# Last four residuals accumulated by transfers, later squares, sample states one tile sooner

**Trace summary.** One profiled execution on the slowest core, in us unless ns is written; L12 is line 12 of the kernel. 1 busy time (PEld: TensorE's weight loads), 2 busy tenths in 40 slices (PEclk: granted clock), 3 DMA queues, 4 the chain that ended last, 5 costly groups with the idle time before them and its releaser, 6 DMA issues.

```text
span 1037.7 us, 16183 instructions; the slowest of 8 cores (1025.4 to 1037.7 us)
## 1 busy us (share of the span) xinstructions
PE 866.7 (84%) x5244; PEld 423.0 (41%) x5244; DVE 554.6 (53%) x1000; ACT 429.3 (41%) x720; POOL 273.9 (26%) x388
## 2 busy tenths in 40 slices
PE   0455888888887989983786999999999899999994
PEld 0322544444444444441333444444446354444441
DVE  0151676676978577762463432776244754366622
ACT  3113676676677565541122332443232423243301
POOL 5121443544434454640020123010410103300001
PEclk9986898898999999997897899999998999999997
DMA  9999974155453356699979624200341201420024
GB/s 198 161 179 159 158 149 82 42 122 123 102 140 89 91 149 174 160 178 200 208 150 167 120 55 109 62 21 1 83 121 36 36 1 41 105 62 1 2 61 102
DMA packets 71282, 108.94 MB, mean 105 GB/s; under 512 B 10128, under 2 KB 50720, under 8 KB 71200
## 3 DMA queue, kind: packets, MB, share of 16 engines
q0 software_dynamic: 39440, 53.22, 34.8%
q1 hardware_dynamic: 31760, 54.68, 16.5%
HBM read 124.60 MB, written 21.82 MB: 141 GB/s over the span
## 4 chain that ended last, share of the span: by engine, by line
PE 53%; DMA 15%; DVE 12%; issue 8%; ACT 5%; POOL 4%; another core or an unknown queue 2%; DVEq 1%; SPq 0%; ACTq 0%; POOLq 0%
PE ps L803 13%; PE ps L777 11%; PE ps L781 11%; PE ps L563 4%; DMA sb_wada<-w_ada 4%; DMA sb_s_S<-st_ret 4%; PE ps L667 3%; DMA o_rets<-sb_s_S 3%; DMA sb_xr<-xp 2%; DMA sb_xt<-x_scr 2%; DVE sb_ac L1463 1%; PE ps L743 1%; ACT sb_ac L1055 1%; DVE sb_aT L1473 1%
## 5 line engine op out<-in xcount | busy, mean ns | idle before, releaser
L781 PE MATMUL ps<-sb_hT,sb_wg 128*128 128x512 bf16 x704 | 168.7, 383 | 19.1 <-DVE sb_aT L1473 17.7
L1463 DVE SCALAR_TENSOR_TENSOR sb_ac<-ps,sb_vfm,sb_ac 128x511 f32<-128x511 f32 (+1 forms) x176 | 131.9, 749 | 77.7 <-ACT sb_ac L1055 61.6
L777 PE MATMUL ps<-sb_hT,sb_wc 128*128 128x512 bf16 x704 | 171.6, 388 | 1.4 <-DMA sb_wg<-w_upg 1.4
L563 PE MATMUL ps<-sb_win,sb_hT 128*128 128x512 bf16 x512 | 128.2, 406 | 12.6 <-DMA sb_win<-w_in 6.7
L1054 ACT ACTIVATE sb_ucar<-ps 128x2 f32<-128x2 f32 x88 | 15.1, 172 | 254.0 <-PE ps L777 253.8
L781 PEld LDWEIGHTS ps<-sb_hT,sb_wg 128*128 128x128 bf16 x704 | 64.7, 98 | 117.1 <-issue 51.0
L777 PEld LDWEIGHTS ps<-sb_hT,sb_wc 128*128 128x128 bf16 x704 | 69.7, 100 | 86.2 <-issue 7.8
L803 PE MATMUL ps<-sb_wdn_hi,sb_aT 128*128 128x512 bf16 x448 | 101.9, 379 | 0.0
L1643 POOL TENSOR_TENSOR sb_h<-sb_xt,sb_sh_row 128x1024 bf16<-128x1024 f32 x28 | 68.6, 2450 | 61.6 <-DVE sb_xt L1168 61.2
L563 PEld LDWEIGHTS ps<-sb_win,sb_hT 128*128 128x128 bf16 x512 | 50.7, 103 | 80.1 <-issue 34.3
L1498 DVE TENSOR_TENSOR sb_yt<-ps,sb_gate_f 128x512 f32<-128x512 f32 x32 | 21.8, 690 | 113.0 <-PE ps L803 62.5
(11 more groups left out here) (248 smaller groups left out, 1259.2 us busy)
## 6 DMA issues: line engine op xcount, KB each, us to landing
sb_wada<-w_ada POOLq DMA_DIRECT2D x12, 1024.0 KB, 24.1
sb_tab<-c_rope SPq DMA_DIRECT2D x16, 512.0 KB, 6.4
sb_xt<-x_scr SPq DMA_DIRECT2D x16, 512.0 KB, 4.5
sb_yt<-x_scr POOLq DMA_DIRECT2D x16, 512.0 KB, 5.9
yp<-sb_yt SPq DMA_DIRECT2D x16, 512.0 KB, 5.1
sb_xt<-xp SPq DMA_DIRECT2D x12, 512.0 KB, 4.9
sb_win<-w_in POOLq DMA_DIRECT2D x6, 1024.0 KB, 61.9
sb_x1t<-xp POOLq DMA_DIRECT2D x12, 512.0 KB, 6.2
```

What stands on the lines that cost most here:

```text
L563: i = e.matmul(ps, hT[:, kc, cols(T % 4)], B["win%d" % j][:, kc, :], start=kc == 0, stop=kc == 7)
L777: i = e.matmul(B["ps" + bu][:, :], wc[:, kc, cols(c)], B["hT0"][:, kc, :], start=kc == 0, stop=kc == 7)
L781: i = e.matmul(B["ps" + bg][:, :], wg[:, kc, cols(c)], B["hT0"][:, kc, :], start=kc == 0, stop=kc == 7)
L1463: i = e.scalar_tensor_tensor(ac[:, sh:512], B["ps" + bu][:, 0:512 - sh], B["vfm"][:, o:o + 1], ac[:, sh:512], ALU.mult, ALU.add)
```

**Timings so far.**

| what | before |
|---|---|
| median of 3 runs | 1042.66 us (1041.4 to 1043.25) |
| the profiled execution, its own time | 1039.37 us |
| its span, slowest core / all cores | 1037.7 us / 1025.4 to 1037.7 us |
| TensorE busy over the span | 866.7 us (84%) |
| TensorE busy, granted clock, 475 to 495 us | 2.28 of 20 us, 0.65 |
| TensorE busy, granted clock, 495 to 520 us | 20.26 of 25 us, 0.87 |
| TensorE busy, granted clock, 545 to 565 us | 10.38 of 20 us, 0.86 |
| moved by transfers, 425 to 545 us | 148 to 213 GB/s |
| first product of up-projection step 16 | 583.66 us |
| first product of the first down-projection | 605.10 us |
| up-projection weights, issue to landing, median | 26.4 us (wc), 35.9 us (wg) |
| 512 KB accumulating transfer of x1, issue to landing | 4.9 us least, 6.9 us median, 61.7 us most |

**Task.**

```python
h = rmsnorm(x, g_mix) * (1.0 + scale_m) + shift_m
proj = h @ w_in                                   # q, k, v, g_ret, x_lru, g_lru
...
s_new = s * chunk_decay + einsum('bhjd,bhjv->bhdv', kc * k_decay, vc)   # retention state, also of each sample
...
mix = jnp.concatenate([ret_out, lru_out], axis=-1) @ w_out
x = x + gate_m * mix                              # the residual of the change
h = rmsnorm(x, g_ffn) * (1.0 + scale_f) + shift_f # needs the sum of squares of x
u = h @ w_up_conv
gv = h @ w_up_gate
uc, s_conv_ffn_new = causal_dwconv(u, s_conv_ffn, conv_ffn_w, conv_ffn_b)
f = (jax.nn.gelu(uc) * gv) @ w_down
x = x + gate_f * f
```

**Change tried.** Tiles 12 to 15 get their residual as the earlier ones do: VectorE writes the gated product into `xr`, GpSimd issues an accumulating transfer from the prompt, SyncE stores it. The four state groups move from slots 12 to 15 to slots 11 to 14. In the first up-projection the two squares of the next stretch go from steps 5 and 11 to 15 and 18, and the two scalings from 7 and 13 to 17 and 20; the other stretches keep theirs. Two waits on `xa` become waits on the banks.

```diff
...
@@ -333,6 +333,10 @@
     return B["hT%d" % ((T // 4) % 2)] if T < NT else B["hT0"]
 
 
+SQ_AT = [(15, 18), (5, 11), (5, 11)]
+SCALE_AT = [(17, 20), (7, 13), (7, 13)]
+
+
 def out_banks(T):
     return ("3", "2") if T < 11 else ("0", "1")
 
@@ -388,16 +392,16 @@
 
 
 def sp_slot(e, G, B, S, F, tau):
-    if tau >= 13:
-        sp_store_S(e, G, B, S, F, tau - 13)
+    if tau >= 12:
+        sp_store_S(e, G, B, S, F, tau - 12)
     if tau + 5 < NT + 4:
         sp_load_x(e, G, B, S, tau + 5)
-    if tau == 12:
+    if tau == 11:
         e.wait_ge(S["s_prod"], 1)
         sp_load_S(e, G, B, S, 0)
-    if tau >= 13:
-        e.wait_ge(S["d_So"], 16 * (tau - 12))
-        sp_load_S(e, G, B, S, tau - 12)
+    if 12 <= tau <= 14:
+        e.wait_ge(S["d_So"], 16 * (tau - 11))
+        sp_load_S(e, G, B, S, tau - 11)
     if tau + 1 < NT:
         e.wait_ge(S["rot"], tau + 1)
         e.dma_start(out=B["tab"][:], in_=G["c_rope"][cols(tau + 1)]).then_inc(S["d_tab"], 16)
@@ -415,11 +419,7 @@
 
 def sp_tail(e, G, B, S, F):
 
-    sp_store_S(e, G, B, S, F, 3)
     sp_load_x(e, G, B, S, NT + 4)
-    e.wait_ge(S["d_So"], 64)
-    for i in range(4):
-        e.dma_start(out=B["xr%d" % i][:], in_=G["xp"][cols(12 + i), :]).then_inc(S["d_xr"], 16)
     e.wait_ge(S["hc"], 16)
     e.dma_start(out=G["o_hpT"], in_=B["hcar"][:]).then_inc(S["d_out"], 16)
     e.dma_start(out=G["o_clpT"], in_=B["xcar"][:]).then_inc(S["d_out"], 16)
@@ -427,7 +427,7 @@
     e.dma_start(out=G["o_retp"].rearrange("h k v -> k h v"), in_=h4(B["Z"][:, :])).then_inc(S["d_rp"], 16)
     sp_store_x1(e, G, B, S, 10)
     for T in range(12, 16):
-        e.wait_ge(S["xa"], T - 11)
+        e.wait_ge(S["d_xr%d" % (T - 12)], 16)
         e.dma_start(out=G["x1_scr"][cols(T), :], in_=B["xr%d" % (T - 12)][:]).then_inc(S["d_x1r"], 16)
         if T == 13:
             sp_store_x1(e, G, B, S, 11)
@@ -614,8 +614,8 @@
     if tau >= 2:
         pe_retT(e, B, S, F, tau - 2, "6")
     pe_scores(e, B, S, F, T)
-    if tau >= 12:
-        pe_s_group(e, B, S, F, tau - 12)
+    if 11 <= tau <= 14:
+        pe_s_group(e, B, S, F, tau - 11)
 
 
 def pe_scores(e, B, S, F, T):
@@ -1063,8 +1063,8 @@
                 act_catr(e, B, S, F, NT - 1, "0")
             if m == 2 and s >= 1:
                 act_ysq(e, B, S, 4 * s - 1, B["aT"][:, 20:22, :])
-            if s + 1 < NST and m in (5, 11):
-                act_square(e, B, S, F, NT + 4 * s + (4 if m == 5 else 5), B["aT"][:, 20:22, :].rearrange("p a b -> p (a b)"))
+            if s + 1 < NST and m in SQ_AT[s]:
+                act_square(e, B, S, F, NT + 4 * s + 4 + SQ_AT[s].index(m), B["aT"][:, 20:22, :].rearrange("p a b -> p (a b)"))
             act_ffn_bg(e, B, S, F, s, m)
         e.wait_ge(S["free6"], F.up("6", "g", s, NFF - 1))
         if s + 1 < NST:
@@ -1095,7 +1095,8 @@
 
 def act_ffn_bg(e, B, S, F, s, m):
     if (s, m) == (0, 15):
-        e.wait_ge(S["xa"], 4)
+        for bank in out_banks(NT - 1):
+            e.wait_ge(S["free" + bank], F.up(bank, "O", NT - 1))
         for half in range(2):
             act_row(e, B, S, F, "5", "gf", half, B["gate_f"])
     if (s, m) == (0, 12):
@@ -1273,19 +1274,14 @@
                     ).then_inc(S["free" + bank], 1)
 
 
-def dve_x1_last(e, B, S, F, T, c):
-
-    e.wait_ge(S["d_xr"], 64)
-    xr = B["xr%d" % (T - 12)]
+def dve_x1_last(e, B, S, F, T):
+
+    if T == 12:
+        e.wait_ge(S["d_So"], 64)
     for half, bank in enumerate(out_banks(T)):
-        tmp = B["sg%d" % half]
         e.wait_ge(S["full" + bank], F.up(bank, "O", T))
-        if T > 12:
-            e.wait_ge(S["xa"], T - 12)
-        e.tensor_tensor(tmp[:], B["ps" + bank][:, :], B["gate_m"][:, cols(half, 512)], ALU.mult).then_inc(S["free" + bank], 1)
-        e.wait_ge(S["free" + bank], F.up(bank, "O", T))
-        i = e.tensor_tensor(xr[:, cols(half, 512)], tmp[:], xr[:, cols(half, 512)], ALU.add)
-    i.then_inc(S["xa"], 1)
+        e.tensor_tensor(B["xr%d" % (T - 12)][:, cols(half, 512)], B["ps" + bank][:, :], B["gate_m"][:, cols(half, 512)], ALU.mult
+                        ).then_inc(S["free" + bank], 1)
 
 
 def dve_ret(e, B, S, F, t):
@@ -1319,8 +1315,8 @@
     sg = B["sg%d" % (T % 2)]
     e.wait_ge(S["tg"], T + 1)
     e.scalar_tensor_tensor(sg[:], sg[:], 1.0, B["ps1"][:, :], ALU.add, ALU.mult).then_inc(S["free1"], 1)
-    if tau >= 12:
-        dve_s_group(e, B, S, F, tau - 12)
+    if 11 <= tau <= 14:
+        dve_s_group(e, B, S, F, tau - 11)
     if tau >= 5:
         dve_x1(e, B, S, F, tau - 5, 0)
 
@@ -1474,12 +1470,12 @@
                                 ).then_inc(S["free" + bg], 1)
             if m == 4 and s > 0:
                 dve_yo(e, B, S, 4 * s - 1)
-            if s + 1 < NST and m in (7, 13):
-                dve_scale(e, B, S, F, NT + 4 * s + (4 if m == 7 else 5))
+            if s + 1 < NST and m in SCALE_AT[s]:
+                dve_scale(e, B, S, F, NT + 4 * s + 4 + SCALE_AT[s].index(m))
             if s == 0 and m == 0:
                 dve_ret(e, B, S, F, NT - 1)
             if s == 0 and 3 <= m <= 6:
-                dve_x1_last(e, B, S, F, 9 + m, c)
+                dve_x1_last(e, B, S, F, 9 + m)
             dve_ffn_bg(e, B, S, F, s, m, c)
         for t in range(4):
             T = 4 * s + t
@@ -1681,6 +1677,10 @@
     e.dma_start(out=B["wdn_hi"][:, 0:7, :], in_=wdn_rows(G, 8, 15)).then_inc(S["d_dn0"], 16)
     e.wait_ge(S["s_vpe"], 1)
     e.tensor_tensor(B["s_rs4"][:], B["s_vpe"][:], B["nhalf"][0:NS, 0:4], ALU.pow).then_inc(S["s_pow"], 1)
+    for T in range(12, NT):
+        for bank in out_banks(T):
+            e.wait_ge(S["free" + bank], F.up(bank, "O", T))
+        e.dma_start(out=B["xr%d" % (T - 12)][:], in_=G["xp"][cols(T), :], accum_op=ALU.add).then_inc(S["d_xr%d" % (T - 12)], 16)
 
 
 def pool_cat(e, B, S, F, i):
@@ -1737,8 +1737,8 @@
     if tau == 1:
         e.wait_ge(S["free5"], F.up("5", "ss1"))
         e.tensor_tensor(B["s_rs"][:], B["s_ms"][:], B["nhalf"][:], ALU.pow).then_inc(S["s_rs"], 1)
-    if 11 <= tau <= 14:
-        pool_s_masks(e, B, S, F, tau - 11, c)
+    if 10 <= tau <= 13:
+        pool_s_masks(e, B, S, F, tau - 10, c)
 
 
 def pool_s_masks(e, B, S, F, g, c):
@@ -1773,8 +1773,6 @@
 
 
 def pool_ffn(e, G, B, S, F, c):
-    pool_rr(e, B, S, F, NT + 4, c)
-    pool_shift(e, B, S, F, NT + 4)
     e.wait_ge(S["d_x1r"], 64)
     e.wait_ge(S["full7"], F.up("7", "srT"))
     pool_load_up(e, G, B, S, 4)
@@ -1784,7 +1782,6 @@
     e.dma_start(out=B["wdn_hi"][:, 7:14, :], in_=wdn_rows(G, 15, NFF)).then_inc(S["d_dn0"], 16)
     e.wait_ge(S["full7"], F.up("7", "swo"))
     e.dma_start(out=B["wdn_lo"][:], in_=wdn_rows(G, 0, 8)).then_inc(S["d_dn1"], 16)
-    pool_rr(e, B, S, F, NT + 5, c)
     w = V(B, "cfw").rearrange("p (m k) -> p m k", k=3)
     for s in range(NST):
         X = NT + 4 * s + 4
@@ -1794,10 +1791,9 @@
             if s == 0:
                 e.wait_ge(S["free7"], F.up("7", "ss2"))
                 e.tensor_tensor(B["s_rs"][:], B["s_ms"][:], B["nhalf"][:], ALU.pow).then_inc(S["s_rs2"], 1)
-            else:
-                pool_rr(e, B, S, F, X, c)
-                pool_shift(e, B, S, F, X)
-                pool_rr(e, B, S, F, X + 1, c)
+            pool_rr(e, B, S, F, X, c)
+            pool_shift(e, B, S, F, X)
+            pool_rr(e, B, S, F, X + 1, c)
         if s == 2:
             e.wait_ge(S["free7"], F.up("7", "ss3"))
             e.tensor_tensor(B["s_rs"][:], B["s_ms"][:], B["nhalf"][:], ALU.pow).then_inc(S["s_rs3"], 1)
```

More of the change, by code:

```diff
@@ L100 @@
        "d_w0", "d_w1", "d_w2", "d_w3", "d_wri", "d_wout"] + ["d_win%d" % j for j in range(6)]
-    + ["d_acc0", "d_acc1", "d_x1st0", "d_x1st1", "d_xr", "d_x1r", "d_out", "d_outT", "d_S", "d_So"]
+    + ["d_acc0", "d_acc1", "d_x1st0", "d_x1st1", "d_xr0", "d_xr1", "d_xr2", "d_xr3", "d_x1r", "d_out", "d_outT", "d_S", "d_So"]
     + ["identb", "sp", "cst", "scT", "mods", "gsmh", "row", "sq", "rr", "hs", "h0", "hh", "rs_in", "rs", "ret", "rot", "tg", "sqr",
-       "scan", "hc", "cat", "xci", "xcb", "bnd", "gsf", "xm", "xa"]
+       "scan", "hc", "cat", "xci", "xcb", "bnd", "gsf", "xm"]
     + ["s_sq", "s_rs", "s_h", "s_xl", "s_qk", "s_xc", "s_qT", "s_qm", "s_krbf", "s_tg", "s_th", "s_la", "s_m", "s_hl", "s_vpe",
```

**Outcome.** Faster: a run takes 0.9% less time than it did.

The changed kernel takes 1034.09 us in the median of four runs, the one before 1042.95 us in the same comparison. The ratio is 0.991, with a 95% interval of 0.9881 to 0.994, so it is faster by 6 to 12 us. One of the four executions (1098.59 us) ran slow on one die with a lower granted clock and is left out of the ratio; the median of the other three is 1032.3 us. The median of all four lies 0.1 us above the forecast range of 1007 to 1034 us, that of the three just inside it. The gain is 9 us (8.9 by the medians) where 22 were forecast, less than half.

The account below looks back on a forecast made before the run. TensorE was taken to be held by waits, not short of work: 32 us removed, 5 given back at the late square and 5 at step 16's weights, so 22 us and 1020.7 us; predicted 1021 us, range 1007 to 1034 us.

Parts of the forecast that it names:

- the end moves with it: After the first up-projection: the later stretches are a dense row of products, so the kernel's end moves with the 32 us.
- The long stand ends: Output projections: TensorE's wait behind state store and residual loads, 17.9 us once, goes; about 18 us gained.
- The two short stands shrink by 2 us: Output projections: the two shorter waits lose some 2 us, as VectorE does one operation per half instead of two.
- About 3 us of low clock behind the long stand: After the idle stretch at the output projections: about 3 us of low clock removed.
- The stand at step 11 ends: First up-projection: a 9.6 us wait from a square that waits for a 13.22 us load goes; 9.6 us gained.
- The state groups one slot sooner cost nothing: Slots 11 to 14: the prediction's sum gives no cost for moving the state groups there.
- The queue is empty 20 us sooner: Weight queue: some 4 MB less traffic, last `xr` stored near 525, groups 4 and 5 issued there instead of at 536.82.
- the weights of step 16 cost 5 us: Step 16: weights land near 555 where the step wants them at about 550; 5 us given back.
- The way named to a slower kernel: Four accumulations take 60 us, are stored at 558, step 16's weights land near 593: 1052 us; slower by over 0.2% given 0.09.
- A new stand of 5 us at the late square: Steps 18 to 19: a load of 5 to 13 us against one 3.5 us step; about 5 us given back.

**Why the prediction was right in direction and wrong in size.**

**The step that failed.** The prediction added up what the change takes off TensorE's waits before step 16 of the first up-projection and said that the end moves with it. It does not. TensorE reached step 16 18.2 us sooner in the mean of the cores, and the down-projection behind it started only 4.1 us sooner (592.7 us instead of 596.8). The prediction never asked when the last weights of the down-projection land, and it put the late square at 5 us, where the six steps around it took 14.1 us more.

**The main cause of what was measured.** The change takes away a stand (a wait of TensorE) of 12.8 to 17.9 us at the second output projection and one of 6.6 to 9.6 us at step 11. At the end of the up-projection two limits then lie over each other. First, the square put off to step 18 waits for a tile that is asked for one step earlier, and costs two stands of 8 to 10 us together and slow products behind them. Second, the down-projection cannot start before its last weights land, 588.9 us in the mean. They are queued behind the weights of groups 4 and 5, these behind the store of the last residual, and the whole 6.8 MB need some 50 us from there. With the squares in steps 12 and 18 instead, the stands of the square were gone and TensorE stood 5.3 to 12.3 us for the down-projection's weights in their place; the start came at 588.2 us. With 3.8 MB of these weights left out as well it came at 580.5, and the kernel took 8.6 us less. TensorE's own work was not the limit.

**The long stand ends: right, but smaller than its term.** The prediction put it at 18 us. That was the slowest core, 17.9 us; the eight cores stood 14.4 us in the mean, and 2.3 us are left. The term for a mean core is 12 us. Either part of the change does this alone: with the states back in their old slots, and with the residuals loaded and added again, the stands at the output projections were three times 2.3 us.

**The two short stands shrink by 2 us: wrong.** The prediction reasoned that VectorE has one operation less. They stayed at 2.3 us each, in the changed kernel and with either part put back. In the kernel before, on its slowest core, a product ended at 505.69 us and TensorE went on at 505.84 beside the add, so it did not wait for the add.

**About 3 us of low clock behind the long stand: wrong place.** Between the starts of step 0 and step 11 TensorE's products took 0.8 us less in the changed kernel (60.0 us busy instead of 60.8). Between step 11 and step 16 they took 3.8 us less (21.3 instead of 25.1), since the stand at step 11 had had slow products behind it. The sum had nothing there.

**The stand at step 11 ends: right.** 9.6 us on the slowest core, 8.2 in the mean, gone. A stand of 3.3 us at a transpose of sample values (step 8) went with it, which the prediction did not count; with the squares put back it stood at 3.7 us, and with the states put back it was absent, so the late squares had removed it.

**The state groups one slot sooner cost nothing: the term that was left out.** The sum has no cost for them. With the groups in slots 11 to 14, four of them instead of three come before the point in slot 15 at which GpSimd issues the first up-projection weights. These went out at 438.5 instead of 431.0 us, landed 23 us later as before, and TensorE stood 4.3 to 8.3 us for them, before at most 4.1, so that step 0 began 6.9 us late. With the groups back in slots 12 to 15 the weights went out at 432.7 and step 0 began 4.4 us sooner, but the down-projection 5.1 us later, since the fourth state's load and store, 2 MB, then compete with the weights. How the fourth group holds up the issue was not taken apart; with the state loads issued ahead of the tile loads it stayed at 438.8 us.

**The queue is empty 20 us sooner, and the weights of step 16 cost 5 us: the cost was met, its reasons only in part.** The prediction took 4 MB out of the stretch. Only the 2 MB of the fourth state left it, as the residuals move the same 2 MB when they are accumulated. The weights ahead of the accumulations were through 12 us sooner (520.7 us instead of 532.6), although issued 7.5 us later. But the last accumulation is issued only when its product is ready, near 517 us, takes 16.1 us in the mean and its store 5 more. The last residual was stored at 538.0 us, not 525, and groups 4 and 5 went out at 538.6 in the mean, 5.5 us later than before, not 12 sooner. The stand at step 16 was 1.9 to 6.9 us, 5.0 in the mean. That it agrees with the forecast is luck: the weights were issued 13.6 us later than forecast and landed in 18 us instead of 30. The way named to a slower kernel, accumulations of 60 us, did not come; their median was 23 to 28 us on the eight cores.

**A new stand of 5 us at the late square: the mis-sized term.** It named the right place. Measured were 2.84 and 7.15 us of stand on the slowest core (8.6 us together in the mean), and after each stand eight products took about 3.5 us instead of 1.89 (granted clock 0.78 from 570 to 593 us). The six steps took 14.1 us more than before, not 5; the rest of the 14.1 are slow products, behind the stand at step 16 too. Even with the forecast 5 us the sum could not have come out: the last weights were issued at 543.1 us in the mean and landed at 588.9, 8 us ahead of the old start of the down-projection and 4 ahead of the new one. In the kernel before they had landed at 584.5, so the change itself moved this limit 4.4 us back.

**Why 9 us and not 22, stretch by stretch** (us gained, forecast beside the mean of the cores of the profiled executions, from the starts of the steps):

| stretch | forecast | measured |
|---|---|---|
| up to step 0 | 0 | -6.9 |
| step 0 to 11 | 18 + 2 + 3 = 23 | 86.6 - 68.4 = 18.2 |
| step 11 to 16 | 9.6 - 5 = 4.6 | 34.0 - 27.1 = 6.9 |
| step 16 to the down-projection | -5 | 21.5 - 35.6 = -14.1 |
| together | about 22 | 4.1 |

The mean core gained 4.1 us by this table and the slowest core's span fell by 7.0 us; the medians of the timed runs differ by 8.9, with 6 to 12 us in the interval. Part of the difference lies in the one execution that was profiled of the kernel before: it took 1039.37 us, 3.6 us below the median of the timed ones, so the table understates the gain by about that. What is left was not followed further.

**What each part is worth** (time as a ratio to the kernel before): with all three parts 0.991; without the sooner states 0.9936; without the late squares 0.9931; without the accumulating transfers 0.9967. The intervals are about 0.003 either way and overlap; only that without the accumulating transfers lies clear of the whole, and just. With them left out the residual loads met the first weights and TensorE stood 12 to 18 us for these at step 0. The parts do not add up: two of them remove the same long stand, and all act ahead of the same landing.

**Transfers beside transfers.** In this stretch two queues share the same engines of transfer. A 1 MB state store took 24.35 us beside the weight loads, and 5.2 to 6.1 us in the changed kernel, where it goes out ahead of them. The Trainium skill's page "DMA: Bandwidth & Descriptors", in "Queues, rings and completion order", says that each such engine takes turns between the queues that have work for it, a packet at a time. The trace agrees that the queues share: residual loads on SyncE's queue made the first weights on GpSimd's land some 10 us later, though these had been issued 7 us ahead of them. That the turns go by the packet no run here shows.

**What to carry to other kernels.**

Before a wait is removed, ask when the last input of the next stage lands, and what sets the time at which its load may be issued: here a buffer that the residuals held. A gain ahead of that landing is worth only its distance to the old start, whatever it takes off the path. Take each term from the mean of the cores beside the slowest, and where a load sits between two operations that are moved, keep their distance in steps and not only their order.

**What the runs showed of the hardware that was not expected.**

After a stand of only 2.84 us the next eight products ran at about half speed, at the lower of TensorE's two clocks, 1.2 GHz instead of 2.4 (granted clock 0.50 from 573.1 to 576.3 us): 3.48 us instead of 1.89 on the slowest core, 2.87 to 3.56 us on the eight. Ahead of the stand came a stretch in which TensorE had no gap (557 to 570 us, busy 13.00 of 13 us, granted clock 0.91). The stand cost 1.6 us more than its own length.

Four loads of 512 KB on another queue, issued 7 us after the first 2 MB of weights, delayed these by about 10 us. In that stretch (448 to 476 us) the transfers moved 196 GB/s, at which 2 MB take 11 us. So the second queue brought no bandwidth of its own.
